# Moving and padding the tiles that feed the second FFN product of a one-core f32 kernel

## The edit

The spacer `align` grows from 80 to 112 elements, so all that lies behind it moves by 128 bytes, to 128 modulo 512. The tile rows of `hT_hi` and `hT_lo` get eight unused elements each: their distance grows from 1024 to 1056 bytes. Tile row kt then begins at 128 + 32 kt modulo 512; over the 22 tile rows every multiple of 32 occurs. A spacer behind each of the two fills 22 x 32 + 320 = 1024 bytes, so what follows keeps its place modulo 512. No instruction, size of operand or wait changes.

```diff
-        sb("align", [P, 80])
+        sb("align", [P, 112])
...
-        hT_hi = sb("hT_hi", [P, FT, T], F32R, to=second)
-        hT_lo = sb("hT_lo", [P, FT, T], F32R, to=second)
+        hT_hi = sb("hT_hi", [P, FT, T + 8], F32R, to=second)[:, :, 0:T]
+        sb("after_high", [P, 80], to=second)
+        hT_lo = sb("hT_lo", [P, FT, T + 8], F32R, to=second)[:, :, 0:T]
+        sb("after_low", [P, 80], to=second)
```

## The computation

```
def swiglu_ffn(x, w_gate, w_up, w_down):          # (256,1024), (1024,2816) twice, (2816,1024)
    return (jax.nn.silu(x @ w_gate) * (x @ w_up)) @ w_down

for layer in range(2):
    h = h + 0.5 * swiglu_ffn(rms_norm(h, ffn1_norm[layer]), ...)
    ...                                             # convolution block, or attention
    h = h + 0.5 * swiglu_ffn(rms_norm(h, ffn2_norm[layer]), ...)
```

## Baseline

| | before |
|---|---|
| device time, median of 3 | 1274.3 us |
| time of the profiled execution | 1273.58 us |
| its span | 1271.8 us |
| TensorE matmul busy | 1263.0 us (99%) |
| TensorE weight load busy | 1075.1 us (85%), overlaps the matmuls |
| VectorE busy | 827.1 us (65%) |
| ScalarE busy | 617.6 us (49%) |
| TensorE's granted clock | 0.999 |
| chain that ended last | TensorE 97%, VectorE 2%, ScalarE 1% |

### One profiled run, no edit

How to read it: one execution, slowest core, us unless ns; L and a number is a source line. 1 busy time by engine, 2 the same in 40 slices (tenths; PEclk the granted TensorE clock), 3 DMA queues, 4 the chain that set the end, 5 groups by cost and what they waited for, 6 DMA issues and landing times.

```text
span 1271.8 us, 16693 instructions
## 1 busy us (share of the span) xinstructions
PE 1263.0 (99%) x6828; PEld 1075.1 (85%) x6828; DVE 827.1 (65%) x953; ACT 617.6 (49%) x761; POOL 85.0 (7%) x122
## 2 busy tenths in 40 slices
PE   9999999999999999999999999999999999999998
PEld 7888877888988888879888889898888888988886
DVE  7565677767767646676767655566674676876653
ACT  5354557444555534453655433355553355555442
POOL 3233010101000002001000000000000110100000
PEclk9999999999999999999999999999999999999999
DMA  9654544446566457545566554656655513666540
GB/s 329 206 164 154 179 155 144 166 165 210 188 198 199 166 198 235 168 131 166 166 198 198 204 181 148 197 166 198 198 168 197 170 63 114 208 193 197 199 165 33
DMA packets 165387, 225.27 MB, mean 177 GB/s; under 512 B 7520, under 2 KB 106436, under 8 KB 165312
## 3 DMA queue, kind: packets, MB, share of 16 engines
q1 hardware_dynamic: 163488, 220.23, 52.8%
q0 software_dynamic: 1808, 3.98, 1.1%
q10 hardware_dynamic: 16, 0.00, 0.0%
HBM read 223.14 MB, written 1.05 MB: 176 GB/s over the span
## 4 chain that ended last, share of the span: by engine, by line
PE 97%; DVE 2%; ACT 1%; issue 0%; POOL 0%; ACTq 0%; POOLq 0%; DVEq 0%
PE acc L675 15%; PE acc L616 15%; PE acc L618 15%; PE acc L617 15%; PE att L675 8%; PE acc L673 8%; PE att L673 4%; PE acc L649 2%; PE acc L653 2%; PE acc L651 2%; PE tp L696 1%; PE att L616 1%; PE att L617 1%; PE att L618 1%; DVE wlo L1521 1%; ACT whi L1169 0%
## 5 line engine op out<-in xcount | busy, mean ns | idle before, releaser
L1521 DVE TENSOR_TENSOR wlo<-raw,whi 128x2048 fp32r<-128x2048 f32 x205 | 467.6, 2289 | 167.0 <-ACT whi L1169 166.5
L1169 ACT ACTIVATE whi<-raw 128x2048 fp32r<-128x2048 f32 x205 | 389.0, 1914 | 99.1 <-PE acc L618 87.0
L675 PE MATMUL acc<-aT,whi 128*128 128x512 f32 x832 | 291.0, 391 | 0.0
L673 PE MATMUL acc<-aT,wlo 128*128 128x256 f32 x832 | 233.6, 281 | 0.0
L675 PEld LDWEIGHTS acc<-aT,whi 128*128 128x128 f32 x832 | 155.6, 187 | 33.9
L616 PE MATMUL acc<-whi,aT 128*128 128x512 f32 x432 | 172.3, 399 | 0.7 <-DVE wlo L1599 0.7
L618 PE MATMUL acc<-wlo,aT 128*128 128x512 f32 x432 | 168.5, 390 | 0.0
L617 PE MATMUL acc<-whi,aT 128*128 128x512 f32 x432 | 168.3, 390 | 0.0
L675 PE MATMUL att<-aT,whi 128*128 128x512 f32 x448 | 157.8, 391 | 0.0
L673 PEld LDWEIGHTS acc<-aT,wlo 128*128 128x128 f32 x832 | 157.2, 189 | 0.0
L616 PE MATMUL acc<-whi,hT_hi 128*128 128x512 f32 x348 | 137.7, 396 | 0.0
(11 more groups left out here) (327 smaller groups left out, 1627.4 us busy)
## 6 DMA issues: line engine op xcount, KB each, us to landing
raw<-in_ffn_w_gate_dram SPq DMA_DIRECT2D x88, 512.0 KB, 4.0
raw<-in_ffn_w_up_dram SPq DMA_DIRECT2D x88, 512.0 KB, 5.1
raw<-in_ffn_w_down_dram SPq DMA_DIRECT2D x88, 512.0 KB, 4.8
raw<-in_w_in_dram SPq DMA_DIRECT2D x70, 512.0 KB, 4.8
raw<-in_conv_w_pw_dram SPq DMA_DIRECT2D x24, 512.0 KB, 5.0
raw<-in_w_kv_dram SPq DMA_DIRECT2D x16, 512.0 KB, 5.0
raw<-in_ret_w_o_dram SPq DMA_DIRECT2D x8, 512.0 KB, 4.3
raw<-in_diff_w_o_dram SPq DMA_DIRECT2D x8, 512.0 KB, 4.3
```

Source lines behind the costliest of these rows:

```text
L673: mm_(bank[:, 0:T], wlo[:, slot, cols], aT_hi[:, kt, :], start=half == 0 and j == 0, stop=False, skip_group_check=True)
L675: last = mm_(bank[:, :], whi[:, slot, cols], aT[:, kt, :, :].rearrange("p a n -> p (a n)"), start=False, stop=half == 1 and j == SLAB_K - ...
L1169: A_(whi[:, slot, :], raw[:, slot, :], ACT.Copy).then_inc(hi_ready, 1)
L1521: V.tensor_tensor(wlo[:, slot, :], raw[:, slot, :], whi[:, slot, :].bitcast(F32), ALU.subtract)\
```

## On the chip

Change in run time: -0.15%.

The changed kernel takes 1272.16 us (median of 20 runs, 1271.61 to 1273.74) against 1274.11 us for the kernel before in runs beside it: 1.95 us less, ratio 0.9985 with a 95% interval of 0.9979 to 0.9991. It is faster, but by 0.15% and by less than half of the 4.3 us that the sum gave.

What follows compares the result with a forecast made beforehand. TensorE's matmul steps were taken to bound the kernel. bT's 1.2 us plus an unknown part of hT's 6.8 us gave 1.8 to 7.7 us; about 4.3 us was taken, predicting 1270.0 us, range 1265.5 to 1277.0.

Steps and rivals of the forecast that it cites:

- the 4.3 us that the sum gave: Predicted total saving on bT's and hT's matmuls, taken as the middle between 1.8 and 7.7 us, all on the path.
- That TensorE sets the end and only the distance between matmuls can move it: TensorE's matmuls, busy 99% of the span and 97% of the last-ending chain; no instruction changes, so only steps can move time.
- That the bT tiles, moved to 128, fall to aT's step, 1.2 us,: bT's 3 x 64 matmuls, moved to 128, would each lose 6.5 ns, saving 1.2 us.
- That the cost belongs to a stationary operand standing at 0 modulo 512: A stationary operand beginning at 0 modulo 512 was said to cost about 6.5 ns that one at 128 does not pay.
- The 6.8 us that hT could lose: Saving if all 1044 matmuls on hT lost the 6.5 ns cost.
- only 0 is slow: Upper case for hT's places: 21/22 of 6.8 us saved, plus bT's 1.2 us, 7.7 us in all.
- only 128 is fast: Lower case for hT's places: 2/22 of 6.8 us saved, plus bT's 1.2 us, 1.8 us in all.
- two tile rows at 128 modulo 512: Tile rows 0 and 16 of hT, counted as standing where the step is known to be short.
- The way to a slower kernel, places dearer than 0 by 6 ns,: Three quarters of hT's matmuls at dearer places: +4.7 us, less bT's 1.2, giving 1277.8 us; slower by over 0.2% had 0.17.
- the band of no change: Whole-kernel time within 0.2% of the kernel before, given a chance of 0.23.

## Looking back

### Why the prediction was right in its direction and too large in its size

In the products that matter here TensorE loads a stationary operand for each matmul and streams up to 512 columns past it. hT (in the second FFN product), bT and aT (in other products) are tiles of activations that serve as the stationary operand while weights are streamed; in the gate and up products the weights are stationary and aT is streamed. A step is the time from the start of one matmul to the start of the next.

The main cause of the measured outcome: with 512 columns streamed, TensorE's step is shortest, 226.7 ns, when the stationary and the streamed operand begin at the same place modulo 256 bytes, and up to 7.4 ns longer when they do not. The change brought the bT tiles to the weights' place, 128, but of hT's 22 tile rows only three. Shown by two kernels: with the 128-byte shift alone all of hT steps in 226.7 ns and the kernel takes 1266.7 us; with the tile rows also spaced 1056 bytes apart instead of 1024 hT steps in 232.1 ns and it takes 1272.16 us, against 1274.1 us and 233.3 ns before.

- **That TensorE sets the end and only the distance between matmuls can move it** held. TensorE's busy time fell by 2.3 us and the device time by 1.95; no other engine moved by over 0.3 us.
- **That the bT tiles, moved to 128, fall to aT's step, 1.2 us,** held nearly: 232.4 to 227.3 ns over 192 matmuls, 0.96 us.
- **That the cost belongs to a stationary operand standing at 0 modulo 512** was wrong as a cause. With weights and aT moved by 128 bytes, hT stood at 128 and kept the slow step of 233.3 ns, aT stood at 0 and kept the fast one of 226.4, and the kernel took 1274.19 us, no change. With only aT moved away from the weights, also the gate and up products slowed, by 4.3 ns a pair, although their stationary operand had not moved: 1278.72 us against 1266.7. It is the difference of the two places. In the kernel before the two explanations gave the same rows, since aT stood where the streamed weights stand (128) and hT and bT did not. That the time fell as forecast is therefore in part luck: 128 was a good place only because the weights stood there, and with the weights at 0 modulo 256 bT at 128 kept its slow step of 232.4 ns.
- **The size, 4.3 us as the middle between 1.8 and 7.7,** is the term that was mis-sized (the middle itself is 4.75 us; 4.3 has no working of its own). The 6.8 us that hT could lose was sized nearly rightly: the shift alone took 7.5 us off with bT's share. What was not is how many places lose it. I halved between "only 0 is slow" and "only 128 is fast"; the second was nearly true. With groups of two to four tile rows held at one place each, steps took 233.2 to 234.1 ns at 32, 96, 160, 192 and 224 modulo 256, and 229.4 at 64. Put together for the 22 tile rows of the changed kernel (three at 128 with 226.7, two at 64 with 229.4, seventeen with 233.5 on average) this gives 232.2 ns, and the trace has 232.1. That agreement is one of the mean alone: in the changed kernel the tile rows at 128 average 230.6, 230.6 and 233.6 ns and those at 224 229.4, so single rows do not follow the times of held places, and whether the change of place from load to load costs something of its own stays open. The lower bound, 1.8 us, would have been near the measured 1.95.
- **One count within that bound was also short:** I gave hT two tile rows at 128 modulo 512; the pattern repeats after 256 bytes, so there are three (0, 8 and 16).
- **The way to a slower kernel, places dearer than 0 by 6 ns,** did not come: the dearest, 224 and 32, are 0.6 to 0.8 ns above 0. The price of that way, 1277.8 us, lay outside the stated range, which ended at 1277.0. The 1270.0 us forecast was 2.2 us too low; the measured time lies in the range, but with 0.15% in the band of no change, to which I had given 0.23 against 0.60 for faster.

### What to carry to other kernels

Where TensorE is the limit and each matmul has a load of its own and streams 512 columns, lay the stationary and the streamed tile so that they begin at the same place modulo 256 bytes, and keep tile rows at a multiple of 256 bytes; here that is worth 6.6 ns of each 233 ns step on hT, and 7.5 us of the kernel, by one spacer of 128 bytes. Products that streamed 256 columns for each load gained nothing from it (119.9 against 120.0 ns). Only this format (fp32r) and these shapes were measured. Spreading tile rows over all places mixes slow ones in and gives most of it back. Where one operand is slower than another of the same shape, both the difference between their places and the places themselves have to be set against the rows: two tiles that share a place with the streamed operand look like a rule about that place.

### What the runs showed of the hardware that was not expected

- A matmul of 128x512 in fp32r on hT, with the place held over many loads, steps in 226.7 ns when both operands begin at the same place modulo 256, in 233.2 to 234.1 ns when they differ by 32, 64, 96, 128, 160 or 224 bytes (stationary minus streamed), and in 229.4 ns at 192. These are places of 0, 32 and so on for the stationary operand against 128 for the streamed; differences of 64 and 192 are not alike, for which no run here has a reason. With aT and bT a difference of 128 gives 232.4 ns. For a pair of 256 and 512 streamed columns a difference of 128 costs 4.3 ns, and for 256 columns alone nothing (119.9 and 120.0 ns). The recorded length of a load hardly shows it: 187 to 188 ns for hT in all of these kernels, so only the step from start to start does.
- The slow step is not even. On hT in the kernel before, about half of the steps take 229 or 230 ns and the others 237 or 238, in turn; with both operands at one place nearly all take 226 or 227 ns. A single step can mislead; a mean over many does not.
- The places of the two operands count together: moving either one alone by 128 bytes changed the step (233.3 to 226.7 ns on hT, 346.5 to 350.8 ns on the pair), and moving both by 128 did not. The Trainium skill (TensorE: Matmul & The Clock Gate, Step-by-step: what each phase is for) describes "two independent read ports", one for the streamed operand and one for the stationary. If the two were independent in time as well, the relative place would cost nothing; here it costs 6.6 ns a step, and the measurement decides. Why it does, no run here shows.
- The Trainium skill (SBUF — State Buffer, Door 1: The DMA port swizzle) says that on-chip memory has lines of 16 bytes and that crossing to a new line is what costs. All places tried are multiples of 32, so by that rule alone they are alike; the 226.7 and 233.3 ns are a second, coarser period of 256 bytes.
- Places between the multiples of 32 were not tried, nor other differences for the gate and up products than 0 and 128, nor the differences other than 128 with the streamed operand anywhere but at 128.
